# Two PSUM banks for the delta input's casts, and an extra unused product per unit of forgetting attention

### What is the reference?

```python
def gated_deltanet_mixer(h, w_in, conv_w, ...):
    proj = h @ w_in                                     # 512 x 1024 @ 1024 x (4096 conv channels + ...)
    qkv, z, ab = jnp.split(proj, [A_CONV_CH, A_CONV_CH + A_V_W], axis=-1)
    qkv = jax.nn.silu(causal_depthwise_conv(qkv, conv_w))
    q, k, v = jnp.split(qkv, [A_QK_W, 2 * A_QK_W], axis=-1)
    q = l2_norm(q.reshape(B, T, A_HEADS, A_DK)) * (A_DK ** -0.5)   # 8 heads of 128
    k = l2_norm(k.reshape(B, T, A_HEADS, A_DK))
    ...

def _forgetting_attention(q, k, v, f_pre, g_q, g_k):    # 8 heads of 64, query blocks of 128
    ...
    for start in range(0, L, Q_BLOCK):
        end = min(start + Q_BLOCK, L)
        logits = jnp.einsum('bhtd,bhsd->bhts', qh[:, :, start:end], kh[:, :, :end]).astype(jnp.float32) * scale
        logits = logits + c[:, :, start:end, None] - c[:, :, None, :end]
        mask = np.arange(start, end)[:, None] >= np.arange(end)[None, :]
        logits = jnp.where(mask, logits, -jnp.inf)
        p = jax.nn.softmax(logits, axis=-1).astype(vh.dtype)
        outs.append(jnp.einsum('bhts,bhsd->bhtd', p, vh[:, :, :end]))
```

### What does the change do?

In the delta input one PSUM bank goes from the projections (4 to 3) to the casts (1 to 2). A cast waits for the scale two rows back, and VectorE does its scale ahead of the convolution of the same step. In forgetting attention each unit gets a product of the identity with 256 columns of constants, written to the bank that the unit's own product then overwrites.

```diff
-        ps = banks(nc, ctx, "pd_ps", 4)
+        ps = banks(nc, ctx, "pd_ps", 3)
         sums = banks(nc, ctx, "pd_sums", 2)
-        spread = banks(nc, ctx, "pd_spread", 1)[0]
+        spread = banks(nc, ctx, "pd_spread", 2)
...
-                if t >= 4:
-                    pe.wait_ge(kept, t - 3)
+                if t >= 3:
+                    pe.wait_ge(kept, t - 2)
...
-                if n:
-                    pe.wait_ge(scaled, n)
-                nc.tensor.matmul(spread[:, :], core.r[0:HA, R_SEL + h * P:R_SEL + (h + 1) * P], inverse(kind),
+                if n >= 2:
+                    pe.wait_ge(scaled, n - 1)
+                nc.tensor.matmul(spread[n % 2][:, :], core.r[0:HA, R_SEL + h * P:R_SEL + (h + 1) * P], inverse(kind),
...
             for t in range(NT):
+                if 0 <= t - CAST_FROM - 1 < NU:
+                    scale(t - CAST_FROM - 1)
                 convolve(t)
...
-                if 0 <= t - CAST_FROM - 1 < NU:
-                    scale(t - CAST_FROM - 1)
...
+KEEP_WARM = 256
...
             def mix(u):
                 h, i = U[u]
                 if u >= 2:
                     pe.wait_ge(weighted, u - 1)
+                nc.tensor.matmul(po[u % 2][:, 0:KEEP_WARM], ident, core.e[:, C_LEVEL:C_LEVEL + KEEP_WARM], start=True, stop=True)
                 pe.wait_ge(act_taken, u + 1)
```

More of the change, by code:

```diff
@@ L656, in project @@
                     pe.wait_ge(split_ready, c)
-                if t >= 4:
-                    pe.wait_ge(kept, t - 3)
+                if t >= 3:
+                    pe.wait_ge(kept, t - 2)
                 hi, lo = split.parts(c % 2)
                 for k in range(KD):
-                    last = matmul_parts(nc, ps[t % 4][:, :], (hi[:, k, j * P:(j + 1) * P], lo[:, k, j * P:(j + 1) * P]),
+                    last = matmul_parts(nc, ps[t % 3][:, :], (hi[:, k, j * P:(j + 1) * P], lo[:, k, j * P:(j + 1) * P]),
                                         (h_t[0][:, k, :], h_t[1][:, k, :]), k == 0, k == KD - 1)
@@ L738, in _ @@
                     act.wait_ge(conved, t - 1)
-                nc.scalar.activation(xp[:, t % 2, 3:3 + T], ps[t % 4][:, :], ACT.Copy).then_inc(kept, 1)
+                nc.scalar.activation(xp[:, t % 2, 3:3 + T], ps[t % 3][:, :], ACT.Copy).then_inc(kept, 1)
                 if chunk_at(t) is not None:
@@ L787, in scale @@
                 dve.wait_ge(cast, n + 1)
-                nc.vector.scalar_tensor_tensor(qk[:, n, :], qk[:, n, :], DK ** -0.5 if n < HA else 1.0, spread[:, :],
+                nc.vector.scalar_tensor_tensor(qk[:, n, :], qk[:, n, :], DK ** -0.5 if n < HA else 1.0, spread[n % 2][:, :],
                                                ALU.mult, ALU.mult).then_inc(scaled, 1)
```

### What did one profiled run look like?

How to read it: one execution, slowest core, us unless ns; L and a number is a source line. 1 busy time by engine, 2 the same in 40 slices (tenths; PEclk the granted TensorE clock), 3 DMA queues, 4 the chain that set the end, 5 groups by cost and what they waited for, 6 DMA issues and landing times. The chain is left out here.

```text
span 3366.3 us, 31668 instructions
## 1 busy us (share of the span) xinstructions
PE 2577.2 (77%) x10713; PEld 1811.0 (54%) x10713; DVE 1902.5 (57%) x3749; ACT 868.3 (26%) x2183; POOL 1325.2 (39%) x977
## 2 busy tenths in 40 slices
PE   6866799888879887978789889997500335999996
PEld 4544588777666676878657674443200224444442
DVE  5523333354231187251136648999988999655555
ACT  3411133421222154131142213333200226211111
POOL 0000232343233212323100126777877885555555
PEclk9977799999889988988975599998755557999998
DMA  3201100022212300212100049999999996999998
GB/s 115 75 25 38 38 14 13 2 88 75 65 62 76 113 1 1 100 51 76 51 4 1 26 142 371 371 365 378 345 351 368 327 324 237 352 404 380 391 396 331
DMA packets 215626, 584.39 MB, mean 174 GB/s; under 512 B 21944, under 2 KB 75608, under 8 KB 215344
## 3 DMA queue, kind: packets, MB, share of 16 engines
q0 software_dynamic: 110592, 402.70, 32.2%
q1 hardware_dynamic: 104880, 179.76, 15.5%
HBM read 580.22 MB, written 2.18 MB: 173 GB/s over the span
## 5 line engine op out<-in xcount | busy, mean ns | idle before, releaser
L2609 POOL DMA_INDIRECT expert_weights<-in_peer_u,expert_ids x384 | 469.0, 1221 | 155.2 <-issue 112.7
L2666 DVE CUSTOM_DVE_ANT_0 expert_weights<-expert_weights,xn 128x1024 f32<-128x1024 f32 x384 | 458.7, 1224 | 56.9 <-DMA expert_weights<-in_peer_u,expert_ids 53.5
L2858 PE MATMUL ex_lone<-expert_weights,ex_diag 128*128 128x512 f32 x512 | 240.3, 624 | 45.0 <-ACT ex_diag L2763 45.0
L2887 PE MATMUL qu_qp<-weights_raw,expert_weights 128*128 128x512 f32 x512 | 244.8, 600 | 11.6 <-DMA weights_raw<-in_peer_v 10.4
L2887 PE MATMUL qu_sp<-weights_raw,expert_weights 128*128 128x512 f32 x512 | 240.6, 592 | 0.0
L2858 PEld LDWEIGHTS ex_lone<-expert_weights,ex_diag 128*128 128x128 f32 x512 | 100.8, 200 | 174.4 <-issue 170.7
L2752 ACT ACTIVATE ex_small<-expert_dots 128x1 f32<-128x1 f32 x256 | 51.2, 200 | 550.1 <-DVE expert_dots L2666 543.2
L1017 POOL TENSOR_TENSOR dc_em<-dc_dec,early_consts 128x512 f32<-128x512 f32 x8 | 11.2, 1417 | 462.0 <-ACT dc_dec L982 462.0
L2887 PEld LDWEIGHTS qu_qp<-weights_raw,expert_weights 128*128 128x128 f32 x512 | 92.6, 189 | 147.5 <-issue 76.5
L2609 POOL DMA_INDIRECT expert_weights<-in_peer_v,expert_ids x128 | 147.8, 1155 | 53.6 <-issue 33.6
L2887 PEld LDWEIGHTS qu_sp<-weights_raw,expert_weights 128*128 128x128 f32 x512 | 97.3, 190 | 122.5 <-issue 122.5
(11 more groups left out here) (547 smaller groups left out, 6684.8 us busy)
## 6 DMA issues: line engine op xcount, KB each, us to landing
weights_raw<-in_peer_v SPq DMA_DIRECT2D x128, 512.0 KB, 6.6
weights_raw<-in_a_w_in SPq DMA_DIRECT2D x24, 1024.0 KB, 5.4
weights_raw<-in_b_w_in SPq DMA_DIRECT2D x16, 1024.0 KB, 5.3
weights_raw<-in_peer_query SPq DMA_DIRECT2D x16, 1024.0 KB, 7.3
weights_raw<-in_w_in SPq DMA_DIRECT2D x14, 1024.0 KB, 5.2
weights_raw<-in_a_w_out SPq DMA_DIRECT2D x8, 1024.0 KB, 5.0
weights_raw<-in_b_w_out SPq DMA_DIRECT2D x8, 1024.0 KB, 5.0
expert_weights<-in_peer_u,expert_ids POOLq DMA_INDIRECT x384, 6.3
```

The costliest lines, as they stand in the source:

```text
L2609: nc.gpsimd.indirect_dma_start(out=row, out_offset=None, in_=table, in_offset=bass.IndirectOffsetOnAxis(ap=ids[:, tile, s:s + 1], axis=0)) ...
L2666: nc.vector.tensor_tensor_reduce(u, u, xn[:, tile, :], 1.0, 0.0, ALU.mult, ALU.add, dot[:, tile % 2, s:s + 1]).then_inc(dotted, 1)
L2858: last = nc.tensor.matmul(acc[FIRST][half][:, :], diag[:, s % DIAGS, :], v_row(FIRST, s)[:, half * 512:(half + 1) * 512], start=False, sto ...
L2887: last = nc.tensor.matmul(acc[tile][half][:, :], w_t[:, k, b, :], v_block(b)[:, half * 512:(half + 1) * 512], start=False, stop=b == BLOCK ...
```

### What were the times without the change?

| | |
|---|---|
| time, median of 3 runs (lowest to highest) | 3357.7 us (3353.52 to 3359.72) |
| the profiled execution's own time | 3368.11 us |
| its span | 3366.3 us |
| TensorE busy / VectorE busy, whole span | 77% / 57% |
| mean granted TensorE clock, whole span | 0.841 |
| delta input: first and last copy of a projected tile begin | 43.2 and 386.1 us |
| forgetting attention: first and last product with v begin | 1773.3 and 1904.6 us |

### Did it help?

The edit saved 3.2% of the run time.

The changed kernel takes 3247.9 us (median of 9 runs) against 3357.05 us before (median of 10 runs). The ratio is 0.9682 with a 95% interval of 0.9658 to 0.9705, by this ratio a gain of 107 us (99 to 115). The time lies within the predicted range, 33 us above the predicted 3215 us. The profiled execution has a span of 3254.8 us and a mean granted clock of 0.855.

What follows compares the result with a forecast made beforehand. Both stages were taken as bound by TensorE, partly or wholly at its lower clock. The sum was 3357.7 - 120 - 25 = 3213 us, or 3267 us with attention's clock low; predicted 3215 us, between 3195 and 3272 us.

Steps and rivals of the forecast that it cites:

- The delta input's term: Delta input: 18 tiles at about 7.0 us, 126 us instead of 252; less a few us, a gain of about 120 us.
- the term for forgetting attention: Forgetting attention: extra columns hold the higher clock, VectorE then bounds the stage at some 100 us; a gain of about 25 us.
- the branch in which attention stays at the lower clock: Forgetting attention: the clock stays at 0.50 despite the extra columns; the whole kernel then takes 3267 us.
- The old pace of 7.0 us a tile returns; 252 us become 126: Delta input, first cast to last copy: eighteen tiles at about 7.0 us instead of 14.0, 126 us instead of 252.
- the second reciprocal and a dip of the clock: Delta input: a few us taken off the gain, leaving about 120 us.
- The second bank takes the wait out entirely: Delta input: TensorE's 78.5 us in 15 waits go, since the scale two rows back is done a whole tile earlier.
- With these gaps the clock falls: Delta input: with TensorE's gaps of about 5 us the granted clock falls to 0.69.
- The extra columns hold the clock in attention, a gain of about 25 us: Forgetting attention: 256 extra columns hold clock 1.00, estimated at 60%; VectorE bounds the stage at some 100 us.
- the comparison with window attention: Forgetting attention: window attention, with similarly short products and a TensorE that idles more, holds 1.00; so the clock holds here, at 60%.
- If the clock stays at 0.50, 29 us are lost: Forgetting attention: at the lower clock 256 extra columns cost 0.9 us in each of 32 units, 29 us in all.

### Why was the prediction right in sum and wrong in one term?

The time was 3247.9 us; 3215 us was forecast, with a range of 3195 to 3272 us. The delta input's term held, and the sign of the term for forgetting attention was wrong. The range still held the time because it reached down to the branch in which attention stays at the lower clock (3267 us).

**The main cause of the gain.** In the delta input TensorE no longer waits for VectorE's scale of the row before, ahead of each cast (the product that spreads a head's inverse norms over 128 partitions), and with the holes gone it runs at its higher clock. The stretch from the first cast to the last copy went from 252.3 to 126.6 us. Of these 125.7 us, 78.5 us are the waits themselves. The other 47.2 us are the same products at a granted clock of 1.00 instead of 0.74 (busy 126.6 us instead of 173.8 us). Moving the scale ahead of the convolution alone, with one bank, took the kernel to 3238.1 us; the two banks alone took it to 3236.6 us. Both are gains of over 3%, and each alone left less than 1 us of these waits, of 78.5 us.

**"The old pace of 7.0 us a tile returns; 252 us become 126": right.** Eighteen tiles took 126.6 us. The prediction then took some 6 us off the gain for the second reciprocal and a dip of the clock, and came to about 120 us. Neither showed: TensorE was idle for 0.05 us in the stretch, at clock 1.00.

**"The second bank takes the wait out entirely": right, but not the only way.** The wait came from a chain: cast n waited for scale n - 1, which stood behind the convolution of the tile that TensorE had just projected. A second bank asks for a scale one row older. The other order does the scale while TensorE projects. Either breaks the chain.

**"With these gaps the clock falls": right, and shown.** With four unused products put into each wait, in a bank taken from the projections, and the order, the single cast bank and the waits left as they were, unused products and waits summed to 79.9 us, against 78.5 us of waits before. But the clock was 0.91 instead of 0.74, and the kernel gained 18 to 36 us. The Trainium skill, "TensorE: Matmul & The Clock Gate", section "HAM oscillation — how this bites in real kernels", describes such a loop: a wait between groups of products, there for a DMA, lets the clock drop, and each next group starts at the lower rate. The trace of the kernel before agrees, with a clock of 0.69 in the stretch from 144 to 168 us and a cast of 2.04 us behind a wait of 6.46 us, where the kernel after has casts of 1.12 us.

**"The extra columns hold the clock in attention, a gain of about 25 us" (60%): wrong.** The unused product of 256 columns in each unit held it for some 17 us; the rest of the stage, 131 us, ran at 0.50. Attention's products with v took 148.1 us instead of 131.3 us, a loss of 16.8 us. In the kernel before with this product alone they took 149.1 us, and the kernel was 12 to 30 us slower. The step that failed was the comparison with window attention, which holds 1.00 with a TensorE that idles more. That stage's idle share told nothing of whether forgetting attention would hold it with 256 more columns. What in window attention's products holds the clock was not tried and stays open. With 512 columns the idea worked in the main: the clock fell four times and came back, averaged 0.93, and the products took 120.3 us. That is 11 us less than with no unused product; the 100 us of the prediction, for a clock that holds throughout, were not reached.

**"If the clock stays at 0.50, 29 us are lost": the other branch came, and its size was too large.** It charged all 32 units with 0.9 us. The first five ran at the higher clock, where before only two did, and took 17.5 us instead of 19.7, so they gained 2.1 us. The other 27 lost 19 us together, 0.7 us each and not 0.9. Part of the added time fell into time in which TensorE had been idle: in the stretches at the lower clock it was idle for 5.5 of 125.8 us before and for 1.5 of 131.2 us after.

**The sum.** 3357 - 125.7 + 16.8 = 3248 us, which is the measured median. That it fits to the microsecond is luck: by the same sum the three kernels with the delta input's gain and no unused product should take 3231 us, and they took 3236.6, 3238.1 and 3242.7 us. The forecast's own sum was 3213 us. The attention term was off by 25 + 17 = 42 us, and the delta term gave 6 us more than forecast; 3213 + 42 - 6 = 3249 us.

### What carries over to other kernels?

Price a wait of TensorE twice: its length, and what the products around it lose if the clock drops in it. Here each 5 us of waiting took another 3 us of clock, and work put into the holes won back 28 of these 47 us with the waits still there. Before adding a buffer to break such a wait, look at where the awaited instruction stands in its own engine's order; moving it ahead of the work that depends on the newest tile may do as much. Unused products to hold the clock are a bet: here 256 columns a unit cost time (148 us against 131 us) and 512 gained (120 us), so try more than one width. Look also for the holes at which the clock falls; those within the attention units were not filled or taken out here.

### What did the runs show that was not expected?

- TensorE can be busy for 129.7 of 131.2 us and stay at a granted clock of 0.50 all the way. With the wider unused product it was busy for only 106.5 of 120.7 us, at a mean clock of 0.93. A high busy share in the rows is no sign that the clock will rise.
- The work ahead of the expert stage is steady from kernel to kernel, and the expert stage is not. From the last copy of a projected tile to attention's first product with v, all eight profiled kernels took between 1384.0 and 1389.5 us. From the first transpose of its norm to the end of the span it took 1393.6 us in the profiled run of the kernel before, 1391.5 us in that of the changed one, and between 1372.4 and 1394.5 us over all eight profiled kernels, none of which changes it. A difference of 15 us in an earlier stage is read better from where the same instruction starts in two traces than from a few end-to-end times. Why that stage varies was not tried.
